# One decoder layer on one core: attention's output product as three float32r products, the gated convolution product on GpSimd

### Which function is being tuned?

```python
y_conv = conv_branch(u_hist, ...)                      # ends in @ w_conv_out
y_attn = einsum('bsa,ad->bsd', attend(...), w_attn_out)   # 512 -> 1024 columns
mix    = einsum('bsd,de->bse', g_conv * y_conv + g_attn * y_attn, w_out)
x      = layer_norm(DN_ALPHA * x + mix, ln1_g, ln1_b)
```

### Which lines change?

In `front`, `w_attn_out` is loaded in eight pieces, rounded to float32r by ScalarE, the remainder taken by GpSimd, and both parts stored to DRAM (`wa_split`). In `attend_prompt`, GpSimd splits each tile's attention output the same way before SyncE stores both parts. In `mix`, each piece of the branch stage becomes three float32r products for each of the four row groups, with weights that SyncE loads piece by piece into a ring of three, and `oT` is loaded in two parts. GpSimd multiplies the convolution gate, in place, one piece ahead of VectorE. The plain `w_attn_out`, which the sample group uses, is loaded in the last block. Some buffers move.

```diff
# front: ScalarE, GpSimd, SyncE
+                def round_piece(u):
+                    if u == 0:
+                        act.wait_ge(wl_loaded, 16 * KD)
+                    nc.scalar.copy(branch_piece(u, 0).bitcast(F32R), branch_piece(u, 1)).then_inc(wl_hi_done, 1)
...
+                    if 3 <= n < 7:
+                        for u in (2 * (n - 3), 2 * (n - 3) + 1):
+                            pool.wait_ge(wl_hi_done, u + 1)
+                            raw = branch_piece(u, 1)
+                            nc.gpsimd.tensor_tensor(raw.bitcast(F32R), raw, branch_piece(u, 0), ALU.subtract).then_inc(wl_split, 1)
...
+                    if n == 8:
+                        sp.wait_ge(wl_split, KD)
+                        for u in range(KD):
+                            sp.dma_start(c.wa_split[u], arena[:, u * D:(u + 1) * D]).then_inc(wl_stored, 16)
# attend_prompt: GpSimd
+                def split_out(t):
+                    pool.wait_ge(t_kept, at.kept[at.turns["o", t]])
+                    nc.gpsimd.tensor_copy(oT_st[:, 0].bitcast(F32R), oT_st[:, 1]).then_inc(o_rounded, 1)
+                    pool.wait_ge(o_rounded, t + 1)
+                    nc.gpsimd.tensor_tensor(oT_st[:, 1].bitcast(F32R), oT_st[:, 1], oT_st[:, 0], ALU.subtract).then_inc(o_split, 1)
                 for g in range(NSLOT):
+                    if g % 4 == 2 and g > 4:
+                        split_out(g // 4 - 1)
# mix: SyncE
+def load_outputs(q, c, first, b):
+    for a in range(2):
+        q.dma_start(first.oT[:, a].bitcast(F32), c.oT[a, :, b * 512:b * 512 + 512].rearrange("(k p) t -> p k t", p=P)).then_inc(first.o_loaded, 16)
...
+                def wa_piece(i):
+                    if i < 8 * NB:
+                        if i >= WA:
+                            sp.wait_ge(ab_full, i - WA + 1)
+                        load_branch_weights(sp, c, wa_ring(i), i, first.wa_loaded[i % WA])
...
                     for f in range(2, KD):
+                        wa_piece(8 * b + f + 1)
                         if f + GS - 2 < KD:
                             gate(b, f + GS - 2)
...
                         branch_input(b + 1)
+                        for i in (8 * b + 9, 8 * b + 10):
+                            wa_piece(i)
                         for f in range(GS):
                             gate(b + 1, f)
...
                         residual(n)
+                        if b == LAST_BLOCK and m < 2:
+                            sp.wait_ge(v_used, 60 + 4 * m)
+                            sp.dma_start(wa[:, 2 * m:2 * m + 2], ...).then_inc(branch_weights, 16)
# mix: GpSimd
+                def gated_conv(i):
+                    pool.wait_ge(g_loaded[i % GS], 48 * (i // GS + 1))
+                    nc.gpsimd.tensor_tensor(conv_b[i % GS], conv_b[i % GS], gates[i % GS][:, 0, :], ALU.mult).then_inc(t1_done, 1)
# mix: TensorE
+                    pe.wait_ge(first.wa_loaded[i % WA], 16 * (i // WA + 1))
                     for k in range(CB):
-                        m = nc.tensor.matmul(pB[f % 2], wa[:, k, f * P:(f + 1) * P], oT[:, k, :], start=(k == 0), stop=(k == CB - 1))
+                        for a, x in ((0, 0), (0, 1), (1, 0)):
+                            m = nc.tensor.matmul(pB[f % 2], wa_ring(i)[:, a, k, :], oT[:, x, k, :], start=(k == 0 and a == x), stop=(k == CB - 1 and a == 1))
# mix: VectorE
-                        dve.wait_ge(g_loaded[i % GS], 48 * (i // GS + 1))
-                        ch.mark(nc.vector.tensor_tensor(t1[:], conv_b[i % GS], gates[i % GS][:, 0, :], ALU.mult))
+                        dve.wait_ge(t1_done, i + 1)
...
-                        nc.vector.tensor_tensor(dst, t1, dst, ALU.add).then_inc(m_done, 1)
+                        nc.vector.tensor_tensor(dst, conv_b[i % GS], dst, ALU.add).then_inc(m_done, 1)
```

More of the change, by code:

```diff
@@ L326, in front @@
                                 "e_counted", "k_loaded"))
+        wl_loaded, wl_hi_done, wl_split, wl_stored = (ph.sem(n) for n in ("wl_loaded", "wl_hi_done", "wl_split", "wl_stored"))
         l_powers, l_begun, l_sided, l_mids, l_counted = (ph.sem(n) for n in ("l_powers", "l_begun", "l_sided", "l_mids", "l_counted"))
@@ L357, in row_of, with branch_piece @@
             return early_row(early, t) if t in EARLY_TILES else later_row(later, t)
+        def branch_piece(u, a):
+            return arena[:, u * D:(u + 1) * D].rearrange("p (a k n) -> p a k n", a=2, k=CB)[:, a]
         def until(e, n):
@@ L417, in _ @@
                             sp.dma_start(hist_rows[:, r, :], c.inp["state_conv"][0, 4 * r:4 * r + 4].rearrange("b h c -> (b h) c")).then_inc(h_loaded, 16)
+                    if n == 3:
+                        sp.wait_ge(turned, 16)
+                        for u in range(KD):
+                            src = c.inp["w_attn_out"][0][:, u * P:(u + 1) * P].rearrange("(k p) f -> p k f", p=P)
+                            sp.dma_start(branch_piece(u, 1), src).then_inc(wl_loaded, 16)
+                    if n == 8:
+                        sp.wait_ge(wl_split, KD)
+                        for u in range(KD):
+                            sp.dma_start(c.wa_split[u], arena[:, u * D:(u + 1) * D]).then_inc(wl_stored, 16)
                     if n == EARLY_AT:
@@ L420, in _ @@
                         sp.wait_ge(turned, 16)
+                        sp.wait_ge(wl_stored, 16 * KD)
                         until(sp, INDEX_ENDS[0])
@@ L500, in _ @@
                         pool.wait_ge(turned, 16)
+                        pool.wait_ge(wl_stored, 16 * KD)
                         until(pool, INDEX_ENDS[0])
@@ L744, in early_relu @@
                     t, m, a, b = STEPS[i]
+                    if i == 0:
+                        act.wait_ge(wl_stored, 16 * KD)
                     act.wait_ge(e_full, 2 * i + 2)
@@ L837, in _ @@
                         evict(n, tb)
+                        if 1 <= n < 5:
+                            round_piece(2 * (n - 1) + tb)
                         for i in steps_at(n, tb, 1):
@@ L1442, in attend_prompt @@
         y_loaded, wc_loaded = ph.sem("y_loaded"), ph.sem("wc_loaded")
+        o_rounded, o_split = ph.sem("o_rounded"), ph.sem("o_split")
         v_loaded = [ph.sem(f"v_loaded{i}") for i in range(len(V_CUTS))]
@@ L1484, in _ @@
                             load_qi(j)
[L1485 to L1490, removed]
+                    sp.wait_ge(o_split, t + 1)
+                    for a in range(2):
+                        for group in range(2):
+                            for x in range(2):
+                                r0 = (4 * group + 2 * x) * HD
+                                sp.dma_start(c.oT[a, r0:r0 + P, rows_at(t)].rearrange("(r d) t -> d r t", d=HD),
+                                             oT_st[x * HD:(x + 1) * HD, a, 2 * group:2 * group + 2, :]).then_inc(oT_stored[t % 2], 16)
                     if t == SAMPLES_AT:
@@ L1637, in keep_out @@
                     n = at.turns["o", t]
-                    if t >= 2:
-                        act.wait_ge(oT_stored[t % 2], 64 * (t // 2))
+                    if t:
+                        act.wait_ge(oT_stored[(t - 1) % 2], O_STORES * ((t + 1) // 2))
                     act.wait_ge(t_full, n + 1)
-                    nc.scalar.copy(oT_st[:, t % 2], ps_t[n % 3][:].rearrange("p (b q) -> p b q", q=P)).then_inc(t_kept, 1)
+                    nc.scalar.copy(oT_st[:, 1], ps_t[n % 3][:].rearrange("p (b q) -> p b q", q=P)).then_inc(t_kept, 1)
                 def exp(g, x):
@@ L1942, in _ @@
                         gather(2 * (g - LAST_GATHERS) + 1)
+                split_out(NT - 1)
+O_STORES = 8 * 16
 KEYS_EARLY = 5
@@ L2036, in __init__ @@
     def __init__(self, ph):
-        self.sc = ph.sb("sc", [S, LS])
+        rows = ph.sb("sc", [2 * S, LS])
+        self.sc = rows[0:S]
+        self.vnew = rows[S:S + DS, 0:4 * 2 * P].rearrange("q (b n) -> q b n", b=4)
+        self.p_new = rows[S:S + DS, 8 * P:9 * P]
         self.selT = ph.sb("selT", [S, 2, P])
@@ L2051, with __init__ @@
 class FirstInputs:
-    def __init__(self, ph):
-        self.oT = ph.sb("oT", [P, CB, 512])
+    def __init__(self, c, ph):
+        self.oT = ph.sb("oT", [P, 2, CB, 512], F32R)
+        self.wa = ph.sb("wa", [P, 2, 2, CB, P], F32R)
+        self.wa_loaded = [ph.sem(f"wa_loaded{i}") for i in range(WA)]
         self.gates = ph.sb("gates", [P, 2, 512])
@@ L2061, in __init__ @@
         self.r_weights = ph.sem("r_weights")
-        self.wide = ph.sb("wide", [P, 2 * LS])
+        self.wide = c.early[:, 0:4 * D]
         self.wo_loaded = ph.sem("wo_loaded")
@@ L2068, with load_branch_weights @@
 NR = 4
+WA = 3
+def load_branch_weights(q, c, dst, i, loaded):
+    q.dma_start(dst.bitcast(F32).rearrange("p a k n -> p (a k n)"), c.wa_split[i % KD]).then_inc(loaded, 16)
+def load_outputs(q, c, first, b):
+    for a in range(2):
+        q.dma_start(first.oT[:, a].bitcast(F32), c.oT[a, :, b * 512:b * 512 + 512].rearrange("(k p) t -> p k t", p=P)).then_inc(first.o_loaded, 16)
 def first_rows(first):
@@ L2142, in _ @@
```

(47 more changed lines are left out.)

5 lines of the change are left out of this document (removed).

### What did one profiled run look like?

How to read it: one execution, slowest core, us unless ns; L and a number is a source line. 1 busy time by engine, 2 the same in 40 slices (tenths; PEclk the granted TensorE clock), 3 DMA queues, 4 the chain that set the end, 5 groups by cost and what they waited for, 6 DMA issues and landing times. The chain is left out here.

```text
span 2721.0 us, 46479 instructions
## 1 busy us (share of the span) xinstructions
PE 2588.0 (95%) x16292; PEld 1692.4 (62%) x16293; DVE 1989.8 (73%) x3029; ACT 1553.2 (57%) x2634; POOL 855.9 (31%) x1053
## 2 busy tenths in 40 slices
PE   8999999999999989999999988999999699999988
PEld 6766888987999945655456655455555444444433
DVE  4976953676998279888877746675453789999968
ACT  2133888753677656888888857521010166666646
POOL 3422433222433301223443323111330133333346
PEclk9999999999999999999999999999999699999999
DMA  3311433231444432200210138744652498988867
GB/s 125 109 54 62 139 111 124 60 83 40 130 138 135 141 108 78 84 22 20 76 50 28 37 121 297 256 144 151 228 169 77 154 375 337 346 321 328 326 248 286
DMA packets 241758, 416.11 MB, mean 153 GB/s; under 512 B 31284, under 2 KB 156988, under 8 KB 232586
## 3 DMA queue, kind: packets, MB, share of 16 engines
q1 hardware_dynamic: 176978, 252.38, 27.7%
q0 software_dynamic: 26160, 85.89, 9.2%
q10 hardware_dynamic: 38416, 75.08, 7.5%
HBM read 319.93 MB, written 97.44 MB: 153 GB/s over the span
## 5 line engine op out<-in xcount | busy, mean ns | idle before, releaser
L557 PE MATMUL p_ps_acc<-p_x_hi,p_w_hi 128*128 128x352 f32 (+2 forms) x1480 | 526.9, 356 | 1.8 <-DVE p_x_lo L861 1.7
L557 PE MATMUL p_ps_acc<-p_x_lo,p_w_hi 128*128 128x352 f32 (+2 forms) x1480 | 518.0, 350 | 0.0
L557 PE MATMUL p_ps_acc<-p_x_hi,p_w_lo 128*128 128x352 f32 (+2 forms) x1480 | 517.8, 350 | 0.0
L902 DVE SCALAR_TENSOR_TENSOR g_shared<-g_late,p_taps,g_shared 128x1024 f32<-128x1024 f32 x360 | 435.1, 1236 | 8.5
L557 PEld LDWEIGHTS p_ps_acc<-p_x_hi,p_w_hi 128*128 128x128 f32 (+1 forms) x1480 | 275.9, 186 | 50.3 <-issue 21.3
L557 PEld LDWEIGHTS p_ps_acc<-p_x_lo,p_w_hi 128*128 128x128 f32 (+1 forms) x1480 | 276.1, 187 | 26.6 <-issue 0.5
L557 PEld LDWEIGHTS p_ps_acc<-p_x_hi,p_w_lo 128*128 128x128 f32 (+1 forms) x1480 | 275.6, 186 | 27.0
L3596 PE MATMUL e_ps_G<-l_wgu,e_xT 128*32 x656 | 290.7, 596 | 1.0 <-ACT e_xT L3657 1.0
L3596 PE MATMUL e_ps_G<-g_shared,e_xT 128*32 128x512 f32 x656 | 290.3, 595 | 0.0
L3596 PE MATMUL e_ps_G<-g_late,e_xT 128*32 128x512 f32 x1312 | 290.2, 595 | 0.0
L480 POOL CAST p_w_hi<-g_late 128x1024 fp32r<-128x1024 f32 x74 | 97.2, 1314 | 597.3 <-PE p_ps_acc L557 578.4
(11 more groups left out here) (644 smaller groups left out, 5587.2 us busy)
## 6 DMA issues: line engine op xcount, KB each, us to landing
g_late<-in_w_in_dram SPq DMA_DIRECT2D x72, 512.0 KB, 4.0
l_wgu<-in_w_gate_dram SPq DMA_DIRECT2D x32, 1024.0 KB, 12.0
l_wgu<-in_w_up_dram SPq DMA_DIRECT2D x32, 1024.0 KB, 14.8
l_wd<-in_w_down_dram SPq DMA_DIRECT2D x30, 1024.0 KB, 12.4
yb<-e_y ACTq DMA_DIRECT2D x41, 512.0 KB
featT<-p_stage ACTq DMA_DIRECT2D x28, 528.0 KB
featT<-p_stage ACTq DMA_DIRECT2D x28, 512.0 KB
g_late<-featT SPq DMA_DIRECT2D x54, 256.0 KB, 5.6
```

Of the source, the lines that this page charges most:

```text
L557: m = nc.tensor.matmul(bank(n, tb)[0:rows, 0:width], wp[:, slot, k, 0:rows], xp[:, k, at], start=(k == 0 and i == 0), stop=(k == KD - 1 an ...
L902: ch.mark(nc.vector.scalar_tensor_tensor(dst, src, wt, dst, ALU.mult, ALU.add))
```

### What were the times without the change?

| what | value |
|---|---|
| time, median of 3 runs | 2725.43 us |
| profiled execution | span 2721.0 us |
| PE busy | 2588.0 us (95%) |
| DVE busy | 1989.8 us (73%) |
| ACT busy | 1553.2 us (57%) |
| POOL busy | 855.9 us (31%) |
| DMA | 416.11 MB, mean 153 GB/s |
| mean granted TensorE clock | 0.978 |
| `mix`, first to last branch product | 1706.5 to 2034.8 us |

### Faster or slower?

Change in run time: +1.8%.

The changed kernel took 2772.66 us, the median of 4 runs (2770.35 to 2779.66), against 2725.55 us for the kernel before on the same chip: a ratio of 1.0181 with a 95% interval of 1.0166 to 1.0196, so 47 us slower.

What follows compares the result with a forecast made beforehand. The prediction took TensorE to bound most of the span, almost without a gap in mix's branch stages. Its terms, 25.6 - 6.4 - 6.4 - 7.5 - 1, gave about 4 us faster: 2721 us, from 2704 to 2739.

Steps and rivals of the forecast that it cites:

- TensorE bounds the branch stages, so 0.8 us a piece, 25.6 us in all, are gained.: Branch stages of mix: twelve float32r products take 2.74 us against 3.54 us, gaining about 25.6 us over 32 pieces.
- More bytes on a full DMA eat the first block's 6.4 us and half of the third's and fourth's.: Branch stages of mix: added transfers cost the first block 6.4 us, the third and fourth together another 6.4 us.
- 2 MB ahead of the residual cost 7.5 us.: After mix's first three branch stages: residual delayed 5 us; all lost in the first block, half in the second, later none.
- The splits in the first phase and in attention run on engines with slack; 1 us.: Splits in front and attention: engines there have slack, so 1 us of loss was allowed.
- The convolution product on GpSimd gives little.: Branch stages of mix: moving VectorE's product frees an engine with idle time, giving little beyond a stage's end.
- The way to the other side: Weight ring of three in mix too short, TensorE waits and its clock falls: about 2738 us; slower by over 0.2%: 0.28.

### Why was the prediction wrong?

The prediction was 2721 us, 4 us faster, within 2704 to 2739 us. The kernel took 2772.66 us, 47 us slower. The main cause is that each 512 KB piece of the attention output's weights is loaded just ahead of its use, in order, through a queue that is already full. With the pieces from the fourth on neither loaded nor waited for, the kernel took 2744.8 us against 2772.5 us with them, both with the convolution product on VectorE. The second cause is GpSimd's subtraction of the weight remainders in the first phase: leaving it out in addition gave 2736.4 us.

- **TensorE bounds the branch stages, so 0.8 us a piece, 25.6 us in all, are gained.** This step failed. The piece itself became shorter by 0.56 us, 2.98 us from its start to the next instruction where plain float32 had 3.54 us; 2.74 us were expected. But with all pieces from the fourth on free of loads the four stages summed to 149.7 us against 152.9 us, and by estimate to about 145.5 us without a late load of the convolution branch that stood behind the third piece. A busy TensorE was taken for the stage's limit. In the first stage VectorE started on a piece every 3.50 us both before the change and with shorter products, and TensorE then waited 0.4 to 0.5 us a piece for it; the last two stages waited for gathers of values, TensorE 10.5 us in all against 4.1 us before.
- **More bytes on a full DMA eat the first block's 6.4 us and half of the third's and fourth's.** The first block was the right place; the size, the mechanism and the other places were not. The first stage grew from 29.7 to 42.8 us, with 13.5 us of waits for pieces and, by an estimate from its rows, 5 us at the lower clock in place of 1.4 us. With the product on VectorE, the pieces from the fourth on cost the second stage 8.7 us, where nothing was counted, and the last two 1.5 us together. Bytes alone don't explain it: with 32 KB loaded of each piece in place of 512 KB the stage was still 42.1 us. One such piece, issued behind the 2 MB of `w_out`, was used 10.1 us after its issue, about 1 us after `w_out` had landed, and a ring of three asks for it only two pieces ahead. That it would be early if it stood ahead of `w_out` was not run. The Trainium skill's page "DMA: Bandwidth & Descriptors", section "Queues, rings and completion order", says that each DMA engine takes a queue's descriptors in ring order; the 10.1 us for 32 KB agree.
- **2 MB ahead of the residual cost 7.5 us.** This term held in kind: the first row tile's sum waited 15.28 us for its rows in place of 9.72 us, and the row tiles of the first block grew by 5.2 us, the second's not at all, the third's by 7.4 us, where nothing was expected: 12.7 us in all. With the residual issued first those two fell by 5.6 and 5.8 us, the branch stages grew by 7.7 us together, and the time fell by 5.4 us, a change that is not clear of noise.
- **The splits in the first phase and in attention run on engines with slack; 1 us.** This step failed too. The first phase ended 13.0 us later and the end of attention added 5.6 us. GpSimd had slack, 48.6 us of waiting for TensorE in the stretch of the taps, but its eight subtractions lengthened VectorE's convolution taps beside them from 1676 to 1825 ns in the mean, and those taps hold the projection there: ScalarE behind them emptied a PSUM bank late, and TensorE stood 8.5 us. Without the subtractions the taps took 1677 ns, that wait was gone and the phase ended 11.4 us earlier; where the pieces were gone too, that was worth 8.4 us of time. The Trainium skill's page "SBUF — State Buffer", section "Who interferes with whom", says that a VectorE instruction with two inputs in SBUF contends with a GpSimd instruction that reads SBUF; the taps are such instructions, and the trace agrees with the 149 ns. At the end of attention eight stores stand where four stood, issued in 5.12 in place of 2.53 us, and TensorE's wait there grew from 4.52 to 9.23 us, the same in each profile with eight stores; no run took this away.
- **The convolution product on GpSimd gives little.** This step failed as well: it is a loss. Alone on the kernel before it cost 15.0 us. By the trace VectorE waited 20.4 us for GpSimd's products, which it had not done before, and the first gather of values in the second stage came 22 us after the stage's start in place of 8.5 us; no run separates the two. In the changed kernel, put back on VectorE, it moved nothing (2772.5 us), most likely since the late pieces held the stages anyway; GpSimd's product without the pieces was not run.
- **The way to the other side** that was named, a ring too short, TensorE waiting for weights in most pieces and falling to the lower clock, is in part what happened: in the changed kernel TensorE waited for five of the first stage's eight pieces and for two of the other 24, and two pieces behind such waits ran at granted clocks of 0.64 and 0.67. Its price of 2738 us came without a sum and was 35 us short.

What stays open is how the 12.4 us that remain without pieces and subtractions divide between the end of attention, the row tiles (11.5 us longer in that run's trace) with the doubled attention output ahead of the residual, and the rest.

### What carries over to other kernels?

An engine that is busy all the time need not be alone in setting a stage's pace: compare the starts of the next engine's work with the length of the product before counting a shorter product as gained. A load put at the end of an in-order queue is late by what stands before it, here 10 us for 32 KB as for 512 KB, so it needs to be asked for as early as that backlog is long. Work moved to an idle GpSimd can be paid for by VectorE, which ran slower beside it and waited for it here, and by everything that stands behind it in GpSimd's own order.

### What was not expected of the hardware?

The eight new GpSimd subtractions of 512 columns took 2213 ns each in the mean beside VectorE's taps, and those taps ran 149 ns longer in the mean over 60. A transfer of 32 KB was used 10.1 us after its issue. One clean loss of 15.0 us, GpSimd's product alone, could not be seen at all in the kernel that had a worse one beside it: 2772.66 us with it and 2772.5 us without.
